# Delta rule in a hybrid decoder step: second head group carried over chunk borders, rounds 3 to 6 in another order

**Trace summary.** One profiled execution on the slowest core, in us unless ns is written; L12 is line 12 of the kernel. 1 busy time (PEld: TensorE's weight loads), 2 busy tenths in 40 slices (PEclk: granted clock), 3 DMA queues, 4 the chain that ended last, 5 costly groups with the idle time before them and its releaser, 6 DMA issues.

```text
span 1979.7 us, 36613 instructions
## 1 busy us (share of the span) xinstructions
PE 1869.2 (94%) x14058; PEld 1712.9 (87%) x14058; DVE 992.4 (50%) x1668; ACT 638.2 (32%) x1109; POOL 839.2 (42%) x756
## 2 busy tenths in 40 slices
PE   7999988988989999999999998888889999999997
PEld 6999978887879999999997886555559999999997
DVE  4887545555464542541555434555552552452452
ACT  4432333334324321221233322344343331221221
POOL 4455544134455554654672000000026754563556
PEclk9999999999989999999999999999999999999998
DMA  5122310000446323223223232877854322322221
GB/s 141 54 74 75 84 30 22 1 0 0 120 117 173 94 74 87 85 75 96 67 71 109 100 104 69 314 275 261 307 165 114 98 83 74 96 85 74 86 64 52
DMA packets 244819, 201.63 MB, mean 102 GB/s; under 512 B 7573, under 2 KB 217751, under 8 KB 244481
## 3 DMA queue, kind: packets, MB, share of 16 engines
q1 hardware_dynamic: 235556, 170.48, 28.6%
q10 hardware_dynamic: 9164, 29.80, 4.1%
HBM read 187.72 MB, written 12.53 MB: 101 GB/s over the span
## 4 chain that ended last, share of the span: by engine, by line
PE 80%; DVE 7%; ACT 3%; issue 3%; POOL 1%; ACTq 1%; DMA 1%; SPq 0%; DVEq 0%; POOLq 0%
PE PS L687 76%; PE PS L690 4%; DVE f L1349 2%; DVE f L1419 2%; ACT f L1916 2%; ACT f L1919 1%; POOL f L2375 1%; ACTq L2284 1%; DVE f L1346 1%; DMA f<-in_cache_k 1%; ACTq L2282 0%; DVE r L1653 0%; DVE f L1576 0%; DVE f L1795 0%; POOL r L2385 0%
## 5 line engine op out<-in xcount | busy, mean ns | idle before, releaser
L687 PE MATMUL PS<-r,r 128*128 128x288 f32 (+2 forms) x9168 | 1312.0, 304 | 6.5 <-DVE r L1365 2.8
L687 PEld LDWEIGHTS PS<-r,r 128*128 128x128 f32 x9168 | 1261.5, 188 | 39.5 <-DVE r L1365 3.5
L1349 DVE TENSOR_TENSOR f<-PS,f 128x512 f32<-128x512 f32 (+7 forms) x454 | 221.1, 513 | 482.8 <-PE PS L687 472.4
L2538 POOL TENSOR_TENSOR r<-f,r 128x1024 fp32r<-128x1024 f32 x128 | 313.3, 2451 | 297.6 <-ACT r L1919 297.1
L1919 ACT ACTIVATE r<-f 128x1024 fp32r<-128x1024 f32 (+3 forms) x251 | 236.6, 955 | 446.0 <-PE PS L687 351.5
L687 PE MATMUL PS<-f,f 128*32 128x256 f32 (+14 forms) x2124 | 234.8, 377 | 25.6 <-ACT f L1919 10.1
L2375 POOL TENSOR_TENSOR f<-f 128x1 f32<-128x1 f32 (+4 forms) x149 | 103.8, 697 | 309.4 <-PE PS L687 196.2
L690 PE MATMUL PS<-f,f 128*128 128x128 f32 (+7 forms) x1190 | 170.6, 287 | 52.7 <-DVE f L1349 17.5
L1919 ACT ACTIVATE f<-PS 128x512 f32<-128x512 f32 (+3 forms) x212 | 114.3, 558 | 324.7 <-PE PS L690 185.9
L687 PEld LDWEIGHTS PS<-f,f 128*32 128x32 f32 (+4 forms) x2124 | 144.2, 145 | 83.1 <-issue 46.1
L690 PEld LDWEIGHTS PS<-f,f 128*128 128x128 f32 (+7 forms) x1190 | 134.4, 146 | 93.3 <-issue 48.0
(11 more groups left out here) (76 smaller groups left out, 735.6 us busy)
## 6 DMA issues: line engine op xcount, KB each, us to landing
f<-in_f_w_up SPq DMA_DIRECT2D x88, 512.0 KB, 3.9
f<-in_cache_k SPq DMA_DIRECT2D x64, 512.0 KB, 5.6
f<-in_cache_v ACTq DMA_DIRECT2D x56, 512.0 KB, 6.5
f<-in_a_w_in SPq DMA_DIRECT2D x32, 512.0 KB, 4.3
f<-in_f_w_down SPq DMA_DIRECT2D x32, 512.0 KB, 3.8
f<-in_a_w_out SPq DMA_DIRECT2D x16, 512.0 KB, 4.4
f<-in_w_kv SPq DMA_DIRECT2D x8, 1024.0 KB, 5.3
out<-f SPq DMA_DIRECT2D x13, 512.0 KB, 4.6
```

The lines of the kernel that those rows point to most:

```text
L687: return nc.tensor.matmul(out, lhsT, rhs, start=start, stop=stop)
L1349: return V.tensor_tensor(out, a, b, op)
L2538: G_.tensor_tensor(upW.lo2[n], upW.raw2[n], upW.hi_f[n], ALU.subtract).then_inc(w_lo, 1)
```

**Timings so far.**

| what | value |
|---|---|
| time, median of 3 runs | 1982.74 us (1982.22 to 1989.27) |
| span of the profiled execution | 1979.7 us |
| PE busy | 1869.2 us, 94% |
| PE weight loads busy | 1712.9 us, 87% |
| DVE busy | 992.4 us, 50% |
| POOL busy | 839.2 us, 42% |
| ACT busy | 638.2 us, 32% |
| share of PE in the chain that ended last | 80% |

**Reference program.**

```python
def step(S, inp):                       # one chunk, all heads
    qi, ki, vi, gi, bi = inp            # gi: running sum of the gates
    diff = gi[..., :, None] - gi[..., None, :]
    decay = jnp.exp(jnp.where(tril, diff, -jnp.inf))
    kb = ki * bi[..., None]
    lmat = jnp.where(strict, jnp.einsum('bhid,bhjd->bhij', kb, ki) * decay, 0.0)
    rhs = jnp.concatenate([vi * bi[..., None], kb * jnp.exp(gi)[..., None]], axis=-1)
    sol = lax.linalg.triangular_solve(lmat + eye, rhs, left_side=True, lower=True, unit_diagonal=True)
    u, w = sol[..., :DV], sol[..., DV:]
    v_new = u - jnp.einsum('bhck,bhkv->bhcv', w, S)
    attn = jnp.einsum('bhid,bhjd->bhij', qi, ki) * decay
    o = (jnp.einsum('bhck,bhkv->bhcv', qi * jnp.exp(gi)[..., None], S)
         + jnp.einsum('bhij,bhjv->bhiv', attn, v_new))
    g_last = gi[..., -1]
    S = (S * jnp.exp(g_last)[..., None, None]
         + jnp.einsum('bhck,bhcv->bhkv', ki * jnp.exp(g_last[..., None] - gi)[..., None], v_new))
    return S, o
```

**Patch.** The second group's last round of a chunk comes after the first group's first round of the next chunk, on every engine, and the loops over chunks are written out. The prompt's staging copies go: TensorE reads queries, keys and values where they lie, and makes the running sum of the gates from `gate` as a broadcast weight against the triangle. For chunk 0 the products with the zero state, and what VectorE does with them, go. In rounds 3 to 6 the product of keys with keys comes ahead of that of queries with keys, ScalarE instead of VectorE copies `ET`, and the attention multiply, its transpose and the multiply for `RR` come later. Round counters of TensorE count half rounds too.

```diff
-        R_DVE = [1, 3, 4, 5, 6, 7, 8, 9, 10, 11, 12, 13]
-        R_ACT = [1, 2, 4, 5, 6, 7, 9, 10, 11]
-        R_POOL = [1, 2, 7]
+        R_PE = [0.5, 1, 2, 2.5, 3, 4, 5, 5.5, 6, 7, 8, 8.5, 9, 10, 11, 12, 13]
+        R_DVE = [1, 3, 4, 4.5, 5, 5.5, 6, 7, 8, 9, 10, 11, 12, 13]
+        R_ACT = [1, 2, 4, 5, 5.5, 6, 7, 9, 10, 11]
+        R_POOL = [1, 1.5, 2, 7]
...
+        def turns(it):
+
+            order = []
+            for r in range(1, ROUNDS + 1):
+                order.append((r, 0, it))
+                if r > 1 and it < NT:
+                    order.append((r - 1, 1, it))
+                if r == 1 and it:
+                    order.append((ROUNDS, 1, it - 1))
+            return order
...
# TensorE
+                    def raw(kind, u):
+                        if c == NT:
+                            return sl((QS, KS, VS)[kind], u)
+                        return qkvT[:, H * kind + 4 * g + u, tokens(c)]
...
+                    if r == 6:
+                        pe.wait_ge(gdv[g], len(R_DVE) * c + upto(R_DVE, 4.5))
+                        for u in range(4):
+                            last = tr(bk(1, u), sl(AM_, u))
+                        last.then_inc(gpe[g], 1)
...
                     if r == 1:
-                        mm(PS[:, b[1], :], ones, G[:, GX, :])
...
+                            for u in range(4):
+                                last = mm(bk(1, u), gate[:, c, 4 * g + u:4 * g + u + 1].to_broadcast([P, P]),
+                                          C[:, C_PROMPT:C_PROMPT + P])
+                        last.then_inc(gpe[g], 1)
...
                     elif r == 3:
                         for u in range(4):
-                            mm(bk(1, u), sl(QS, u), sl(KHT, u))
+                            last = mm(bk(2, u), sl(KHT, u), sl(KHT, u))
+                        last.then_inc(gpe[g], 1)
...
                         for u in range(4):
-                            last = mm(bk(2, u), sl(KHT, u), sl(KHT, u))
+                            last = mm(bk(1, u), raw(0, u), sl(KHT, u))
                     elif r == 4:
                         for u in range(4):
-                            tr(bk(0, u), sl(AM_, u))
-                        for u in range(4):
-                            last = tr(bk(1, u), sl(EE, u))
+                            last = tr(bk(0, u), sl(EE, u))
...
-                        else:
+                        elif c:
                             for u in range(4):
                                 mm(bk(2, u), sl(KHT, u), S[:, 4 * g + u, :])
...
-                            last = mm(bk(3, u), sl(PT, u), sl(ZZ, u))
+                            last = mm(bk(3, u), sl(PT, u), sl(ZZ if c else VS, u))
...
# VectorE, rounds 3 and 4
+                    elif r == 3:
+                        pool(1)
+                        dve.wait_ge(gpe[g], len(R_PE) * c + upto(R_PE, 2.5))
+                        tt(G[:, EE, :], b[2], G[:, DE, :], ALU.mult).then_inc(gdv[g], 1)
+                        return
...
                     elif r == 4:
-                        link(copy(G[:, ET, :], b[1]))
-                        ins = tt(G4(PT), u4(b[1]), bu(ident, 4), ALU.add)
+                        act(4)
+                        ins = tt(G4(PT), G4(ET), bu(ident, 4), ALU.add)
...
+                def attention(g):
+
+                    G = gA if g == 0 else gB
+                    dve.wait_ge(gac[g], len(R_ACT) * it + upto(R_ACT, 1))
+                    dve.wait_ge(gpl[g], len(R_POOL) * it + upto(R_POOL, 1.5))
+                    dve.wait_ge(gpe[g], len(R_PE) * it + upto(R_PE, 3))
+                    for u in range(4):
+                        n = slice(u * P, (u + 1) * P)
+                        last = V.scalar_tensor_tensor(G[:, AM_, n], PS[:, 4 * g + 1, n], gs[g][4][:, u:u + 1],
+                                                      G[:, DD, n], ALU.mult, ALU.mult)
+                    last.then_inc(gdv[g], 1)
+
+                def far(g):
+
+                    G = gA if g == 0 else gB
+                    dve.wait_ge(gpl[g], len(R_POOL) * it + upto(R_POOL, 1.5))
+                    tt(G[:, RR, :], PS[:, 4 * g + 2, :], G[:, DR, :], ALU.mult).then_inc(gdv[g], 1)
+
+                for r, g, c in turns(it):
+                    turn(r, g, c)
+                    if r == 4 and g == 0 and sample:
+                        attention(0)
+                    if r == 5 and g == 0 and sample:
+                        far(0)
+                    if r == 3 and g == 1:
+                        attention(0)
+                    if r == 4 and g == 1:
+                        far(0)
+                        attention(1)
+                    if r == 5 and g == 1:
+                        far(1)
...
-            delta((0, 1), 0, False)
-            with dve.Fori(1, NT) as i:
-                ch.enter(DELTA_LINKS * i + (-DELTA_LINKS))
-                delta((0, 1), i, False, i + (-1))
-                ch.leave(DELTA_LINKS, NT - 1)
-            delta((0,), NT, True, NT - 1)
+            for it in range(NT + 1):
+                delta(it)
...
# ScalarE: stage() goes for the prompt; rounds 4 and 6
+                    if r == 6:
+                        act.wait_ge(gpe[g], len(R_PE) * c + upto(R_PE, 5.5))
+                        copy(G[:, ATT, :], b[1]).then_inc(gac[g], 1)
...
                     elif r == 4:
-                        ins = copy(G[:, ATT, :], b[0])
+                        ins = copy(G[:, ET, :], b[0])
```

More of the change, by code:

```diff
@@ L58 @@
 TB = (0, 24, 48)
-DELTA_LINKS = 18
 C_ID, C_ONE, C_PROMPT, C_SAMPLE = 0, 128, 256, 768
@@ L437, in upto @@
             return sum(1 for x in rounds if x <= r)
[L439 to L447, removed]
+        def turns(it):
[7 more added lines that the diff above has]
+            return order
         (QS, KS, VS, DD, DA, DE, DR, KD, KHT, EE, RR, ATT, ET, PT, E2, E2T) = range(16)
         KH, AM_, E4, E4T, E8, NN, NTT, Z1, N2, N2T, Z2, N4T, Z3, ZZ, TQ, VN, OO = (
-            KS, E2T, DD, DA, DE, DR, EE, DD, DA, E2T, KHT, DE, RR, E2, ET, DR, EE)
+            KS, DD, DD, DA, DE, DR, EE, DD, DA, E2T, KHT, DE, RR, E2, ET, DR, EE)
         GX = E2T
@@ L908, in out_piece, with delta, before, turn @@
                     last.then_inc(cm_done, 1)
-            def delta(groups, it, sample, done=None):
-                def before(g, r):
+            def delta(it):
+                sample, done = it == NT, it - 1
+                def before(g, r, c):
                     for s, rounds in ((gdv[g], R_DVE), (gac[g], R_ACT)):
                         if r in rounds:
-                            pe.wait_ge(s, len(rounds) * it + upto(rounds, r))
-                for r, g in turns(groups):
+                            pe.wait_ge(s, len(rounds) * c + upto(rounds, r))
+                def turn(r, g, c):
@@ new lines, in turn @@
+                    if r > 1:
+                        before(g, r - 1, c)
+                    if r == 2 and c == 0 and g == 0:
+                        pe.wait_ge(tr_evac, 1)
+                    if r == 1:
+                        if c == NT:
+                            pe.wait_ge(stgP[g], 1)
+                            last = mm(PS[:, b[1], :], ones, G[:, GX, :])
+                        else:
+                            for u in range(4):
+                                last = mm(bk(1, u), gate[:, c, 4 * g + u:4 * g + u + 1].to_broadcast([P, P]),
+                                          C[:, C_PROMPT:C_PROMPT + P])
+                        last.then_inc(gpe[g], 1)
+                        if c == 0:
+                            pe.wait_ge(cm_evac, B_IN + 34)
+                        if c == NT:
+                            pe.wait_ge(stgA[g], 1)
+                        if c >= 2:
+                            pe.wait_ge(f_z, 2 * (c - 2) + g + 1)
+                        for u in range(4):
+                            tr(bk(3, u), raw(2, u))
+                        if c == NT:
+                            pe.wait_ge(stgP[g], 2)
+                        if c:
+                            pe.wait_ge(gdv[g], len(R_DVE) * c)
@@ L941, in delta @@
                         for u in range(4):
-                            last = tr(bk(3, u), sl(VS, u))
+                            last = tr(bk(2, u), raw(1, u))
                     elif r == 2:
@@ L1016, in delta @@
                             last = mm(bk(2, u), sl(ATT, u), sl(VN, u))
-                        if not sample:
+                        if c < NT:
                             for u in range(4):
@@ L1020, in delta @@
                     last.then_inc(gpe[g], 1)
-                    if g == groups[-1]:
-                        if r == 11 and done is not None:
+                for r, g, c in turns(it):
+                    turn(r, g, c)
+                    if c == it and g == (0 if sample else 1):
+                        if r == 11 and it:
                             for gg in range(2):
@@ L1027, in delta @@
```

(106 more changed lines are left out.)

129 lines of the change are left out of this document (45 added, 84 removed).

**Outcome.** Faster: a run takes 1.6% less time than it did.

The changed kernel takes 1951.01 us (median of 4 runs, 1949.33 to 1952.57) against 1982.48 us (4 runs): a ratio of 0.9838, 95% interval 0.9821 to 0.9856, or 31.5 us less. The span of its profiled execution is 1949.0 us, before 1979.7 us.

The account below looks back on a forecast made before the run. TensorE, with holes at the chunk borders, was taken as the limit in the four prompt chunks. Gains of 16 + 5 + 3.7 + 1 = 25.7 us, less 2 us for new waits, gave 1959 us, range 1948 to 1972.

Parts of the forecast that it names:

- holes of some 8.3 us in each: TensorE in the four prompt chunks of the delta rule: some 8.3 us idle per 59.56 us chunk, at the chunk border.
- the carry of the second group over the chunk border: Chunk border: second group's round 13 behind the first group's next round 1 fills TensorE's waits of 1.71 and 2.43 us.
- chunk 0 would gain 5 us: First prompt chunk: 5 us of TensorE's idle time to go, besides the products with a zero state.
- the sample chunk 1 us: Start of the sample chunk: perhaps 1 us gained, since afterwards TensorE runs through.
- the cause of the largest: Prompt chunks: ScalarE's output sums stand ahead of the now urgent copy of ET; listed under what stays, without a size.
- 16 us were forecast: Chunks 1 to 3: 5 to 6 us of the 8.3 us idle in each to go, 16 us in all.
- The dropped staging copies were off TensorE and give little by themselves: Prompt's staging copies: dropping them was to give little by itself; no term in the sum.
- The attention multiply moved out of the way: VectorE's wait at the chunk border: moving multiply and transpose away shares in the 5 to 6 us a chunk.
- Chunk 0's products with a zero state: Chunk 0: 16 products, 32 of the rows' matmuls, go; at 11.01 us for 96 that is 3.7 us.
- The 2 us for new waits: Whole kernel: 2 us taken off the 25.7 us sum for new waits.
- The state load: In-order queues: it starts only after the second group, now after the sample's first round, and TensorE may wait there.
- The 1995 us of that rival: TensorE waits at the state load and VectorE's deferred multiplies delay round 6 by 6 us a chunk; slower: chance 0.03.

**Why the forecast was right in direction and range, and too small.**

The forecast was 1959 us, 23.7 us less; measured were 31.5 us less. It had said that TensorE bounds the four prompt chunks with holes of some 8.3 us in each, that the carry of the second group over the chunk border would close 5 to 6 us of them, that chunk 0 would gain 5 us and another 3.7 us of products, the sample chunk 1 us, and that new waits would take 2 us.

**The main cause** of the gain is the carry over the chunk border. With the old order of turns put back alone the kernel took 1969.5 us, 18.5 us more; up to the middle of the sample chunk it lost 15.0 us. With the border carried, TensorE finds the other group's products of round 13 and round 1 to do while the first group's round 2 and 3 are prepared. It works in two ways, and the forecast saw one:

- *Holes closed.* TensorE's idle time fell from 7.82 to 4.69 us a chunk, 3.1 us, where 5 to 6 were forecast. The three holes at the border, 5.35 us together, did go, but 3.0 us of waits came in their place (0.17, 0.79, 0.25 and 1.80 us); a hole of 0.69 us later in the chunk went too. The forecast had named the cause of the largest: ScalarE now sums the last chunk's outputs ahead of its copy of ET, the matrix that round 5 needs, and that copy has become urgent. In the trace those sums run from 380.16 to 382.69 us, the copy at 382.72, VectorE's add behind it at 383.42 and TensorE's round 5 at 384.17; in chunk 0, which has no sums, there is no such hole. No run moved the sums, so this is read from the trace.
- *The clock kept.* Before, holes of about 1.7 and 2.0 to 2.4 us were followed in each of chunks 1 to 3 by a stretch at a lower granted clock, 0.83 over the 10 us there; after, it stays at 1.00. This was the step that failed: the forecast took all idle time as what could be won and all busy time as fixed, though the windows it quoted showed clocks of 0.97 and 0.94. Busy time fell by 1.65 us a chunk. With the two holes of the kernel before filled with useless transposes and nothing else changed, the clock stayed at 1.00, the chunk fell from 59.56 to 58.29 us, and the whole kernel took 1973.8 us, 8.5 us less. The Trainium skill describes such a case in "TensorE: Matmul & The Clock Gate", section "HAM oscillation — how this bites in real kernels": waits for DMA between bursts of products throttle the engine, so that the next burst starts slow. The trace agrees, with 32 matmuls at 5.37 us behind the holes and 3.79 us with the holes filled; here the waits are for other engines, and shorter than those of the page's case.

For chunks 1 to 3 the two errors met by luck: 16 us were forecast, and they gained 14.2 us (4.54, 4.78 and 4.87 us from one end of round 13 to the next).

**"The dropped staging copies were off TensorE and give little by themselves"** failed for chunk 0. In the steady chunks TensorE does not wait for GpSimd's copies; at the start of the delta rule there was nothing to cover them, and TensorE waited 4.41 us for GpSimd, then ran round 1 slowly. The change starts round 1 at 267.85 instead of 272.83 us. With GpSimd's staging put back for chunk 0 alone the wait was 4.41 us again and the kernel took 1955.2 us, 4.2 us more. This term of 5 us was missing from the sum and is most of the miss. The start of the sample chunk gained about 2 us where 1 was forecast: the hole of 1.58 us ahead of its round 1 is gone.

**The attention multiply moved out of the way** was taken as part of the gain and is none. With it alone put back in its old place, ahead of the multiply for EE (the matrix of which ET is the transpose), the kernel took 1948.8 us, 2.3 us less, which is within the scatter, and the chunk 53.94 instead of 54.78 us. With both it and the order of turns put back the time was 1968.7 us, no more than with the order of turns alone.

**Chunk 0's products with a zero state** were sized rightly: 3.7 us by 32 matmuls of a row of 96; put back, they cost 3.6 us in the trace and 4.8 us in the medians. Chunk 0 as a whole gained 10.1 us behind its start, with the first group's next round 1 done in both kernels; forecast were 8.7.

**The 2 us for new waits** were too few: the new waits came to 3.0 us in each of three chunks, part of which the forecast had allowed for by closing only 5 to 6 of 8.3 us. The 2.9 of 31.2 us given back behind the delta rule are something else: matmuls there ran at the lower clock in other places than before, and part of that came back by the end. The state load, named as the strongest way to end slower, held nothing up: the sample's round 7 started right behind its round 6. The 1995 us of that rival do not come out of its own terms: 6 us in each of four chunks on 1959 us are 1983, and the wait for the load had no price.

**What stays open.** The single runs account for 15.0 us (order of turns), 4.7 (staging of chunk 0) and 3.6 (zero products), less 1.7 (attention multiply), together 21.6 of 31.2 us at the sample chunk's round 7, its middle. The 15.0 us hold some 5 us of clock: with the order of turns put back alone, the first of chunks 1 to 3 kept a clock of 1.00 and took 57.0 us, the others fell to 0.94 and 0.97 and took 60.5 and 59.3, at nearly the same idle time. Of the other 9.6 us, the run with order and multiply both put back locates most: its chunks 1 to 3 take 57.0, 57.0 and 58.0 us, where those of the kernel before took 59.3 to 60.0, some 7 us in all. The filled holes account for 1.27 us a chunk of that as clock. The rest would be the 0.69 us hole ahead of round 10, gone since TensorE announces the first products of round 9 before the longer ones behind them, and the copy of ET on ScalarE and the staging dropped in later chunks; these are read from the rows and were not run alone.

**What to carry to other kernels.**

Read the clock column beside the busy share: busy time at a lower clock is time to be won too, and a hole that lets the clock fall costs itself and slow work behind it. In a pipeline of two in-order streams, look at the borders of the loop for the places where both stand at their first rounds, and carry one stream over; only then see whether shortening a single stream's chain still pays. Price a helper's preparation apart for the first pass, where nothing covers it.

**What the runs showed of the hardware.**

The same holes did not always bring the clock down: with the old order of turns, chunk 1 had waits of 0.49, 1.61, 0.25 and 2.27 us and kept a clock of 1.00, while chunk 2, with 0.48, 1.61, 0.25 and 2.62 us, was at 0.94, the slow matmuls starting right behind the wait of 1.61 us. With the attention multiply put back as well, waits of 0.48 and 1.61 us stood in all three chunks and the clock fell behind them in the third alone (1.00, 1.00 and 0.97 over the chunks). Times scatter with the clock from run to run: with the staging of chunk 0 put back, two runs took 1952.6 and 1953.0 us at a mean clock of 0.990 and two 1957.4 and 1957.5 us at 0.985. What fell was a factor of two, between 2.4 and 1.2 GHz: with the holes filled, round 1 of chunk 0, which no filling covered, ran at a granted clock of 0.50 between 270 and 275 us, the two records of its first matmul of 512 columns taking 2.04 us against 1.02 us for the same in chunk 1:

```profile
270.00:275.00 5.00, 2.66 (x6) 1.55 (x7) 0.00 (x0) 0.63 (x2) 2.81 (x7) 0.50 0.38 96
...
272.34 2.04 PE L687 MATMUL PS<-f,f 128*128 128x512 f32 x2 [4.42 <-POOL f L2375]
...
331.91 1.02 PE L687 MATMUL PS<-f,f 128*128 128x512 f32 x2
```

That useless products made a kernel faster, by 8.5 us for 28 transposes a chunk (4.4 us of them by the middle of the sample chunk), was not expected at that size.
